# Sums of squares gathered on VectorE for two norms, and two stores to memory cut into sixteen parts each

## Chip, cores and metric

The kernel runs on one core of one Trainium2 chip. The metric is device time in microseconds for one execution of the whole program.

## What is computed

One layer of a hybrid decoder for 256 prompt tokens and 8 x 8 sample tokens (320 in all, model width 2048), all in float32. What matters here:

```python
n = rms_norm(x, norm1_g)              # x / sqrt(mean(x*x) + 1e-6) * gain
p = n @ w_in                          # query, keys, values, gates, shift, merge
# sparse attention on one part of p, an RWKV-7 scan on another
m = sigmoid(g_a) * (o_att @ w_a) + sigmoid(g_b) * (y_rw @ w_b)
h = x + m @ w_out
y = h + conv_ffn(rms_norm(h, norm2_g))   # gated, causal convolution of width 3
```

Outputs are y for both groups, the new key and value rows, the sample window cache shifted by eight rows, and the recurrent, shift and convolution states.

## The kernel before

Activations are held with features on the 128 partitions and the 320 tokens along the row: `xT` has 16 tiles of 128x320 for the width of 2048. A float32 product is made from rounded high and low parts in three passes of TensorE (`three_passes`, L340). Weights come in granules of 128 x (4 x 256), 512 KB: SP loads a granule (`Parts.load`, L218), ScalarE rounds it to the high part (`round`, L224), VectorE subtracts to get the low part (`cut`, L228), and TensorE makes 24 products with it. There are four slots. Load j waits for cut j - 4, rounding j waits for its load and for TensorE to be done with granule j - 4. The program is a row of blocks written out by hand. In each, every engine runs its own list in order and meets the others by semaphores; all five engines meet at the block's end.

Three blocks are touched.

`load_and_norm` loads x, transposes it on TensorE (L455), copies each tile to `xT` on ScalarE (L438), squares it on VectorE (L471), and sums the squares over the partitions by a product with a matrix of ones (L459), accumulated over the sixteen tiles. ScalarE takes the root (L440), VectorE the reciprocal (L473). The squares have two buffers, so square k waits for sum k - 2 (`summed_each`). The sums are written behind all transposes in TensorE's list.

`project_qkv` normalises (`norm_parts`, L356 and L361, high part on ScalarE, L376) and runs 44 granules of `w_in` in eleven groups. POOL clears a corner of a tile (L612), stores `xT` to `x_kept` (L613), waits for all sixteen low parts, stores them to `n_lo_kept` (L615), and waits for both. SP's list issues, right behind the load of granule 12, eight copies of 1008 KB from the old window cache to the new one (L526), memory to memory, and then the load of granule 13. After the last granule SP stores the new rows. `x_kept` is read again in `merge`, `n_lo_kept` in a later projection.

`project_out` multiplies by `w_out` in 32 granules. After each four granules, a half turn, VectorE adds two result tiles to `xT` (`add`, L2551). After the last products TensorE transposes 88 small tiles of the convolution state (L2536), which ScalarE copies out (L2595), and then sums the squares of sixteen tiles (L2541), which VectorE makes (L2574) with the same two buffers. ScalarE's root is at L2597 and VectorE's reciprocal at L2576. ScalarE loads its table for the root behind the copies. The feed-forward block begins behind it.

Of the kernel before, what the change touches and what calls it, by code (L numbers as in the profile page):

```python
# [16 lines left out]
ALU = mybir.AluOpType  # L17
# [228 lines left out]
def _layer(nc, a, o, top):  # L246
# [152 lines left out]
    def load_and_norm():  # L399
        w = Carve(work)  # L400
        xin = w(3, DM)
        vrow = w(P)
        crow = w(4, P)
        sq = w(2, NT)
        rms = w(NT)
        grow = w(4 * HD)
        vec_in, x_in = sem("vec_in"), sem("x_in")
        vec_t, vec_got, x_t, x_got = sem("vec_t"), sem("vec_got"), sem("x_t"), sem("x_got")
        squared, summed, rooted, inverted = (sem(f"n1_{n}") for n in ("squared", "summed", "rooted", "inverted"))
        with nc.Block() as block:  # L410
            @block.sync
            def _(sp):
                sp.dma_start(cst[:, :], a["shape_constants"]).then_inc(const_in, 16)
                for t, (t0, n) in enumerate(TOK):
                    src = a["x_prompt"][0, t0:t0 + n, :] if t < 2 else a["x_sample"].rearrange("b t d -> (b t) d")
                    sp.dma_start(xin[0:n, t, :], src).then_inc(x_in, 16)

                sp.wait_ge(x_in, 48)
                for g in range(4):
                    parts.load(sp, 0, g, a["w_in"].rearrange("l (k p) c -> p (l k) c", p=P)[:, 4 * g:4 * g + 4, 0:256])  # L420

            @block.scalar
            def _(act):
                for name, (r0, n) in VEC.items():
                    act.dma_start(vrow[r0:r0 + n, :], a[name].rearrange("l (t p) -> (l t) p", p=P)).then_inc(vec_in, 16)
                cw = a["conv_w"].rearrange("l w (t p) -> (l w) t p", p=P)
                for j in range(3):
                    act.dma_start(crow[0:88, j, :], cw[j]).then_inc(vec_in, 16)
                act.dma_start(crow[0:88, 3, :], a["conv_b"].rearrange("l (t p) -> (l t) p", p=P)).then_inc(vec_in, 16)
                act.dma_start(grow[0:1, 0:HD], a["q_gain"]).then_inc(vec_in, 16)  # L430
                act.dma_start(grow[0:1, HD:4 * HD], a["k_gains"].rearrange("l a d -> l (a d)")).then_inc(vec_in, 16)
                act.wait_ge(vec_t, 1)
                nc.scalar.copy(vecs[:, :], bank[7][:, 0:NVEC]).then_inc(vec_got, 1)
                nc.scalar.copy(conv[:, :, :], bank[6][:, 0:352].rearrange("p (a b) -> p a b", b=88)).then_inc(vec_got, 1)
                nc.scalar.copy(gains[:, :, :], bank[5][:, 0:256].rearrange("p (a b) -> p a b", b=HD)).then_inc(vec_got, 1)
                for k in range(KD):
                    act.wait_ge(x_t, k + 1)
                    nc.scalar.copy(xT[:, k, :], bank[k % 4][:, 0:NT]).then_inc(x_got, 1)  # L438
                act.wait_ge(summed, 1)
                nc.scalar.activation(rms, bank[4][:, 0:NT], ACT.Sqrt, bias=const("eps")[:, 0:1], scale=1.0 / DM).then_inc(rooted, 1)  # L440

            @block.tensor
            def _(pe):
                pe.wait_ge(const_in, 16)
                pe.wait_ge(vec_in, 16 * (len(VEC) + 6))
                nc.tensor.transpose(bank[7][:, 0:NVEC], vrow[0:NVEC, :], ident[0:NVEC, 0:NVEC])
                for j in range(4):
                    nc.tensor.transpose(bank[6][:, 88 * j:88 * j + 88], crow[0:88, j, :], ident[0:88, 0:88])
                nc.tensor.matmul(bank[5][:, 0:256], const("ones")[0:1, :], grow[0:1, :], start=True, stop=True).then_inc(vec_t, 1)
                pe.wait_ge(x_in, 48)  # L450
                for k in range(KD):
                    if k >= 4:
                        pe.wait_ge(x_got, k - 3)
                    for t, (t0, n) in enumerate(TOK):
                        last = nc.tensor.transpose(bank[k % 4][:, t0:t0 + n], xin[0:n, t, k * P:(k + 1) * P], ident[0:n, 0:n])  # L455
                    last.then_inc(x_t, 1)
                for k in range(KD):
                    pe.wait_ge(squared, k + 1)
                    last = nc.tensor.matmul(bank[4][:, 0:NT], const("ones"), sq[:, k % 2, :], start=k == 0, stop=k == KD - 1)  # L459
                    last.then_inc(summed_each, 1)  # L460
                pe.wait_ge(summed_each, KD)
                pe.sem_inc(summed, 1)

            @block.vector
            def _(dve):
                parts.start_split(dve)
                for k in range(KD):
                    dve.wait_ge(x_got, k + 1)
                    if k >= 2:
                        dve.wait_ge(summed_each, k - 1)  # L470
                    nc.vector.tensor_tensor(sq[:, k % 2, :], xT[:, k, :], xT[:, k, :], ALU.mult).then_inc(squared, 1)  # L471
                dve.wait_ge(rooted, 1)
                nc.vector.reciprocal(rstd1, rms).then_inc(inverted, 1)  # L473

# [8 lines left out]
    def project_qkv():  # L483
# [16 lines left out]
        with nc.Block() as block:  # L500
# [108 lines left out]
            @block.gpsimd  # L609
            def _(pool):  # L610

                nc.gpsimd.memset(pkv[64:P, 2, :], 0.0).then_inc(cleared, 1)  # L612
                pool.dma_start(x_kept, xT[:, :, :]).then_inc(low_out, 16)  # L613
                pool.wait_ge(lowered, KD)
                pool.dma_start(low_dram, nL[:, :, :]).then_inc(low_out, 16)  # L615
                pool.wait_ge(low_out, 32)

            @block.vector
            def _(dve):
# [1866 lines left out]
    def project_out():  # L2486
        added = sem("wo_added")
        squared, summed, rooted, inverted = sem("wo_squared"), sem("wo_summed"), sem("wo_rooted"), sem("wo_inverted")
        rows_in, rows_t, rows_got = sem("up_rows_in"), sem("up_rows_t"), sem("up_rows_got")
        high, low = sem("wo_high"), sem("wo_low")  # L2490
        rows = [work[0:2 * DB, 7680:11776], work[0:2 * DB, 11776:15872], later[0:2 * DB, :]]
        GROUPS = (32, 32, 24)
        v = Carve(work, 0)
        sq, rms = v(2, NT), v(NT)
        mH_parts = [overlay("m_hi_a", "work", 0, [P, 8, NT]), overlay("m_hi_b", "work", 15872, [P, 8, NT])]
        mH = [mH_parts[k // 8][:, k % 8, :] for k in range(KD)]
        mL = overlay("m_lo", "work", mT_at, [P, KD, NT])
# [4 lines left out]
        with nc.Block() as block:  # L2502
# [8 lines left out]
            def _(pe):  # L2511
# [22 lines left out]
                for g, n in enumerate(GROUPS):  # L2534
                    for t in range(n):
                        last = nc.tensor.transpose(bank[4 + g][:, 16 * t:16 * t + 16], rows[g][:, t * P:(t + 1) * P], ident[0:2 * DB, 0:2 * DB])  # L2536
                last.then_inc(rows_t, 1)
                pe.wait_ge(added, KD + 4)
                for k in range(KD):
                    pe.wait_ge(squared, k + 1)  # L2540
                    nc.tensor.matmul(bank[0][:, 0:NT], const("ones"), sq[:, k % 2, :], start=k == 0, stop=k == KD - 1).then_inc(summed, 1)  # L2541

            @block.vector
            def _(dve):
                dve.sem_inc(added, 4)

                def add(i, u):
                    parts.done(dve, i * 8, 4 * u + 3)
                    for h in range(2):
                        x = xT[:, ds(i * 4 + (2 * u + h), 1), :].rearrange("p a t -> p (a t)")  # L2550
                        nc.vector.tensor_tensor(x, x, bank[2 * u + h][:, 0:NT], ALU.add).then_inc(added, 1)  # L2551

                def turn(i, first):
                    for u in range(2):
                        for q in range(4):
                            if first and u == 0:
                                for k in range(4 * q, 4 * q + 4):
                                    dve.wait_ge(high, k + 1)
                                    nc.vector.tensor_tensor(mL[:, k, :], mT[:, k, :], mH[k].bitcast(F32), ALU.subtract).then_inc(low, 1)
                            parts.cut(dve, i * 8, 4 * u + q)  # L2560
                        if u:
                            add(i, 0)
                        elif not first:
                            add(i - 1, 1)

                turn(0, True)
                with dve.Fori(1, 4) as i:
                    turn(i, False)
                add(3, 1)
                dve.wait_ge(added, KD + 4)  # L2570
                for k in range(KD):
                    if k >= 2:
                        dve.wait_ge(summed, k - 1)
                    nc.vector.tensor_tensor(sq[:, k % 2, :], xT[:, k, :], xT[:, k, :], ALU.mult).then_inc(squared, 1)  # L2574
                dve.wait_ge(rooted, 1)
                nc.vector.reciprocal(rstd2, rms).then_inc(inverted, 1)  # L2576

# [1 line left out]
            def _(act):  # L2579
# [13 lines left out]
                act.wait_ge(rows_t, 1)  # L2593
                for g, n in enumerate(GROUPS):
                    nc.scalar.copy(prev[:, 32 * g:32 * g + n, :], bank[4 + g][:, 0:16 * n].rearrange("p (a b) -> p a b", b=16)).then_inc(rows_got, 1)  # L2595
                act.wait_ge(summed, KD)
                nc.scalar.activation(rms, bank[0][:, 0:NT], ACT.Sqrt, bias=const("eps")[:, 0:1], scale=1.0 / DM).then_inc(rooted, 1)  # L2597

    project_out()
# [401 lines left out]
```

## Time and profile before

| | us |
|---|---|
| median of 3 runs | 2813.65 (2812.25 to 2819.71) |
| the profiled execution's own time | 2813.26 |
| its span, first to last instruction | 2811.4 |
| TensorE busy | 2517.0 |
| VectorE busy | 1418.7 |
| ScalarE busy | 1015.6 |
| POOL busy | 469.9 |

Times in the rows are microseconds from the span's start. PE is TensorE, PEld its weight loads, DVE VectorE, ACT ScalarE, SP SyncE; a q behind a name is the engine's queue. A timeline row gives start, duration, engine, line, operation, tile written and tiles read, how many such instructions were merged, and in brackets the idle time before it with what ended it. A row of merged instructions covers the stretch from the first to the last. The mean granted clock over the span is 0.918, where 1.00 is 2.4 GHz and 0.50 is 1.2 GHz. The clock's first change in the trace is at 49.4 us, so for the time before that the clock column says nothing.

### The profile page before, as it was taken

The page shows a single profiled execution, that of the slowest core. Times are in us where ns is not written, and L with a number is a line of the kernel's source. Part 1 is how long each engine was busy: PE and PEld are TensorE (multiplying, and loading weights), DVE is VectorE, ACT ScalarE, POOL GpSimd, SP SyncE. Part 2 cuts the span into 40 slices and gives each one's busy share as a digit, 9 for nine tenths or more (in the row PEclk, how much of TensorE's full clock was granted, in tenths as well). Part 3 has the DMA queues.
Part 4 walks back from the last instruction along what each step waited for, and adds up shares of the span by engine and source line. Part 5 has one row for each costly group of instructions (what it writes and reads, how often), then busy time and mean ns, then how long its engine had stood idle before and what let it go on. Part 6 is the DMA issues. An engine that isn't in the chain of part 4 may idle for free. (4 is left out here: it accounts for less than half of the span.)

```text
span 2811.4 us, 60420 instructions
## 1 busy us (share of the span) xinstructions
PE 2517.0 (90%) x23034; PEld 2241.8 (80%) x23034; DVE 1418.7 (50%) x2701; ACT 1015.6 (36%) x1985; POOL 469.9 (17%) x649
## 2 busy tenths in 40 slices
PE   6897895887799699999998979899999999999898
PEld 3895673444798477777776979799999999999898
DVE  4553441343354366666654544476666433666532
ACT  3333332444333433333332433244443322444332
POOL 0000006663000344343442000000000000000000
PEclk9996556898899799999999989899999999999999
DMA  4843005885653233332333755244443444444453
GB/s 150 282 143 117 0 0 185 302 288 203 200 150 84 56 76 79 75 79 73 75 75 93 242 141 159 64 154 151 151 150 120 151 149 137 149 146 147 129 158 105
DMA packets 369884, 379.05 MB, mean 135 GB/s; under 512 B 37626, under 2 KB 329549, under 8 KB 368409
## 3 DMA queue, kind: packets, MB, share of 16 engines
q1 hardware_dynamic: 363956, 358.77, 41.9%
q0 software_dynamic: 1296, 13.11, 1.2%
q10 hardware_dynamic: 4438, 4.40, 0.6%
q8 instruction: 144, 2.36, 0.3%
q14 instruction: 50, 0.41, 0.0%
HBM read 356.53 MB, written 27.94 MB: 137 GB/s over the span
## 5 line engine op out<-in xcount | busy, mean ns | idle before, releaser
L228 DVE TENSOR_TENSOR ffn_lo<-ffn_raw,ffn_hi 128x1024 fp32r<-128x1024 f32 x264 | 319.4, 1223 | 367.0 <-ACT ffn_hi L224 366.8
L224 ACT CAST ffn_hi<-ffn_raw 128x1024 fp32r<-128x1024 f32 x264 | 275.5, 1048 | 558.4 <-PE banks L340 522.3
L340 PE MATMUL banks<-n_hi,ffn_hi 128*128 128x320 f32 x1408 | 437.5, 311 | 15.7 <-DVE ffn_lo L228 15.7
L340 PE MATMUL banks<-n_lo_ffn,ffn_hi 128*128 128x320 f32 x1408 | 436.5, 310 | 0.0
L340 PE MATMUL banks<-n_hi,ffn_lo 128*128 128x320 f32 x1408 | 436.3, 310 | 0.0
L340 PEld LDWEIGHTS banks<-n_hi,ffn_hi 128*128 128x128 f32 x1408 | 265.5, 189 | 17.0 <-issue 16.9
L340 PEld LDWEIGHTS banks<-n_lo_ffn,ffn_hi 128*128 128x128 f32 x1408 | 265.6, 189 | 0.0
L340 PEld LDWEIGHTS banks<-n_hi,ffn_lo 128*128 128x128 f32 x1408 | 265.6, 189 | 0.0
L340 PE MATMUL banks<-g_hi,ffn_hi 128*128 128x320 f32 x704 | 220.4, 313 | 13.5 <-DVE ffn_lo L228 13.5
L2143 POOL TENSOR_TENSOR gate_low<-work,gate_high 128x512 fp32r<-128x512 f32 x128 | 169.0, 1321 | 329.1 <-ACT gate_high L2024 329.0
L340 PE MATMUL banks<-g_lo,ffn_hi 128*128 128x320 f32 x704 | 219.4, 312 | 0.0
L340 PE MATMUL banks<-g_hi,ffn_lo 128*128 128x320 f32 x704 | 219.3, 312 | 0.0
L340 PE MATMUL banks<-n_hi,gate_high 128*128 128x320 f32 x512 | 188.8, 369 | 5.0 <-ACT work L2029 4.2
L340 PE MATMUL banks<-n_hi,gate_low 128*128 128x320 f32 x512 | 159.3, 311 | 0.0
L340 PE MATMUL banks<-n_lo_shift,gate_high 128*128 128x320 f32 x512 | 159.2, 311 | 0.0
L2769 POOL COPY ffn_work<-ffn_work 128x2 f32<-128x2 f32 x88 | 23.3, 265 | 781.3 <-ACT ffn_work L2740 543.5
L340 PEld LDWEIGHTS banks<-g_hi,ffn_hi 128*128 128x128 f32 x704 | 133.9, 190 | 14.0 <-issue 14.0
L228 DVE TENSOR_TENSOR merge_lo<-merge_raw,merge_hi 128x1024 fp32r<-128x1024 f32 x64 | 78.2, 1224 | 119.8 <-ACT merge_hi L224 118.4
L340 PEld LDWEIGHTS banks<-g_lo,ffn_hi 128*128 128x128 f32 x704 | 134.1, 190 | 0.0
L340 PEld LDWEIGHTS banks<-g_hi,ffn_lo 128*128 128x128 f32 x704 | 133.9, 190 | 0.0
L340 PE MATMUL banks<-n_hi,shift_hi 128*128 128x320 f32 x400 | 124.4, 311 | 8.4 <-DVE shift_lo L228 8.4
L340 PE MATMUL banks<-n_hi,qkv_hi 128*128 128x320 f32 (+1 forms) x336 | 106.3, 317 | 21.6 <-DVE qkv_lo L228 21.6
(443 smaller groups left out, 5611.1 us busy)
## 6 DMA issues: line engine op xcount, KB each, us to landing
ffn_raw<-w_up SPq DMA_DIRECT2D x176, 512.0 KB, 3.6
ffn_raw<-w_down SPq DMA_DIRECT2D x88, 512.0 KB, 3.5
work<-w_in SPq DMA_DIRECT2D x128, 256.0 KB, 2.9
ring_attention<-cache_kv_sel SPq DMA_DIRECT2D x96, 256.0 KB, 4.3
shift_raw<-w_in SPq DMA_DIRECT2D x48, 512.0 KB, 3.6
qkv_raw<-w_in SPq DMA_DIRECT2D x40, 512.0 KB, 4.6
xT<-cache_kv_cmp SPq DMA_DIRECT2D x64, 256.0 KB, 4.1
work<-cache_kv_cmp SPq DMA_DIRECT2D x64, 256.0 KB, 5.2
```

Source lines behind the costliest of these rows:

```text
L224: self.nc.scalar.copy(self.hi[:, j % 4, :, 0:n], self.raw[:, j % 4, :, 0:n]).then_inc(self.rounded, 1)
L228: self.nc.vector.tensor_tensor(self.lo[:, j % 4, :, 0:n], self.raw[:, j % 4, :, 0:n], self.hi[:, j % 4, :, 0:n].bitcast(F32), ALU.subtract ...
L340: ins = nc.tensor.matmul(out, lhs, rhs, start=first and n == 0, stop=last and n == 2)
L2143: nc.gpsimd.tensor_tensor(gate_low[n % 4][:, :, :], gate_raw[n % 4], gate_high[n % 4][:, :, :].bitcast(F32), ALU.subtract).then_inc(gate_c ...
L2769: nc.gpsimd.tensor_copy(dst[:, 0:2], ub[:, u, T:T + 2])
```

## The change

Four things are changed.

In the first norm VectorE squares two tiles in one instruction, adds the two halves, and TensorE sums the eight results.

```diff
-        sq = w(2, NT)
+        sq = w(2, 2, NT)
...
-                for k in range(KD):
-                    pe.wait_ge(squared, k + 1)
-                    last = nc.tensor.matmul(bank[4][:, 0:NT], const("ones"), sq[:, k % 2, :], start=k == 0, stop=k == KD - 1)
+                for k in range(KD // 2):
+                    pe.wait_ge(paired, k + 1)
+                    last = nc.tensor.matmul(bank[4][:, 0:NT], const("ones"), sq[:, k % 2, 0, :], start=k == 0, stop=k == KD // 2 - 1)
                     last.then_inc(summed_each, 1)
...
-                for k in range(KD):
-                    dve.wait_ge(x_got, k + 1)
+                for k in range(KD // 2):
+                    dve.wait_ge(x_got, 2 * k + 2)
                     if k >= 2:
                         dve.wait_ge(summed_each, k - 1)
-                    nc.vector.tensor_tensor(sq[:, k % 2, :], xT[:, k, :], xT[:, k, :], ALU.mult).then_inc(squared, 1)
+                    both = xT[:, 2 * k:2 * k + 2, :]
+                    nc.vector.tensor_tensor(sq[:, k % 2], both, both, ALU.mult).then_inc(squared, 1)
+                    dve.wait_ge(squared, k + 1)
+                    nc.vector.tensor_tensor(sq[:, k % 2, 0, :], sq[:, k % 2, 0, :], sq[:, k % 2, 1, :], ALU.add).then_inc(paired, 1)
```

In the projection POOL stores the low parts tile by tile as they come about, and then `xT` tile by tile, each store awaited before the next is issued.

```diff
-                pool.dma_start(x_kept, xT[:, :, :]).then_inc(low_out, 16)
-                pool.wait_ge(lowered, KD)
-                pool.dma_start(low_dram, nL[:, :, :]).then_inc(low_out, 16)
-                pool.wait_ge(low_out, 32)
+                for k in range(KD):
+                    pool.wait_ge(lowered, k + 1)
+                    pool.dma_start(low_dram[:, k:k + 1, :], nL[:, k:k + 1, :]).then_inc(low_out, 16)
+                    pool.wait_ge(low_out, 16 * k + 16)
+                for k in range(KD):
+                    pool.dma_start(x_kept[:, k:k + 1, :], xT[:, k:k + 1, :]).then_inc(low_out, 16)
+                    pool.wait_ge(low_out, 16 * (KD + k) + 16)
```

In the output projection VectorE squares each pair of result tiles behind the addition that finished it, and adds the pair to a running total; TensorE sums the total alone. VectorE's loop over the four turns is written out.

```diff
-                pe.wait_ge(added, KD + 4)
-                for k in range(KD):
-                    pe.wait_ge(squared, k + 1)
-                    nc.tensor.matmul(bank[0][:, 0:NT], const("ones"), sq[:, k % 2, :], start=k == 0, stop=k == KD - 1).then_inc(summed, 1)
+                pe.wait_ge(gathered, 8)
+                pe.wait_ge(added, KD + 4)
+                nc.tensor.matmul(bank[0][:, 0:NT], const("ones"), total, start=True, stop=True).then_inc(summed, 1)
...
+                def gather(i, u):
+                    both = xT[:, ds(i * 4 + 2 * u, 2), :]
+                    dve.wait_ge(added, i * 4 + (2 * u + 6))
+                    nc.vector.tensor_tensor(sq, both, both, ALU.mult).then_inc(squared, 1)
+                    dve.wait_ge(squared, i * 2 + (u + 1))
+                    nc.vector.tensor_tensor(sq[:, 0, :], sq[:, 0, :], sq[:, 1, :], ALU.add).then_inc(paired, 1)
+                    dve.wait_ge(paired, i * 2 + (u + 1))
+                    dve.wait_ge(gathered, i * 2 + u)
+                    nc.vector.tensor_tensor(total, total, sq[:, 0, :], ALU.add).then_inc(gathered, 1)
+                    dve.wait_ge(gathered, i * 2 + (u + 1))
...
                         if u:
                             add(i, 0)
+                            gather(i, 0)
                         elif not first:
                             add(i - 1, 1)
-
-                turn(0, True)
-                with dve.Fori(1, 4) as i:
-                    turn(i, False)
+                            gather(i - 1, 1)
+
+                nc.vector.memset(total, 0.0).then_inc(cleared, 1)
+                dve.wait_ge(cleared, 1)
+                for i in range(4):
+                    turn(i, i == 0)
                 add(3, 1)
-                dve.wait_ge(added, KD + 4)
-                for k in range(KD):
-                    if k >= 2:
-                        dve.wait_ge(summed, k - 1)
-                    nc.vector.tensor_tensor(sq[:, k % 2, :], xT[:, k, :], xT[:, k, :], ALU.mult).then_inc(squared, 1)
+                gather(3, 1)
```

POOL's list in `project_qkv` before; `qkv_low_out` counts the stores' landings, `n1_lowered` the low parts that are ready:

```order
L612 MEMSET work 64x2560
L613 DMA x_kept<-xT 128x5120
L615 DMA n_lo_kept<-n_lo_qkv 128x5120 [waits n1_lowered]
L500 UNCONDITIONAL_BRANCH [waits qkv_low_out]
L738 UNCONDITIONAL_BRANCH [waits barrier_Pool_Activation_PE_DVE_SP_gather]
```

and of the change:

```order
L615 MEMSET work 64x2560
L618 DMA n_lo_kept<-n_lo_qkv 128x320 [waits n1_lowered]
L618 DMA n_lo_kept<-n_lo_qkv 128x320 [waits n1_lowered,qkv_low_out] x15
L621 DMA x_kept<-xT 128x320 [waits qkv_low_out] x16
L503 UNCONDITIONAL_BRANCH [waits qkv_low_out]
```

The two stores have become 32, the low parts stand ahead of `xT`, and from the second on each waits for the one before it.

VectorE's list at the end of `project_out` before; `merge_lo` is the low part of a weight granule, `wo_summed` counts TensorE's sums:

```order
L2551 TENSOR_TENSOR xT<-xT,banks 128x320 [waits parts_used]
L2551 TENSOR_TENSOR xT<-xT,banks 128x320
L2574 TENSOR_TENSOR work<-xT 128x320 [waits wo_added]
L2574 TENSOR_TENSOR work<-xT 128x320
L2574 TENSOR_TENSOR work<-xT 128x320 [waits wo_summed] x14
L2576 RECIPROCAL oT<-work 128x320 [waits wo_rooted]
```

and of the change, from the last granule's cuts on:

```order
L228 TENSOR_TENSOR merge_lo<-merge_raw,merge_hi 128x1024 [waits parts_rounded] x3
L2559 TENSOR_TENSOR xT<-xT,banks 128x320 [waits parts_used]
L2559 TENSOR_TENSOR xT<-xT,banks 128x320
L2564 TENSOR_TENSOR gated_rows<-xT 128x640 [waits wo_added]
L2566 TENSOR_TENSOR gated_rows<-gated_rows 128x320 [waits wo_squared]
L2569 TENSOR_TENSOR oT<-oT,gated_rows 128x320 [waits wo_gathered,wo_paired]
L2559 TENSOR_TENSOR xT<-xT,banks 128x320 [waits parts_used,wo_gathered]
L2559 TENSOR_TENSOR xT<-xT,banks 128x320
L2564 TENSOR_TENSOR gated_rows<-xT 128x640 [waits wo_added]
L2566 TENSOR_TENSOR gated_rows<-gated_rows 128x320 [waits wo_squared]
L2569 TENSOR_TENSOR oT<-oT,gated_rows 128x320 [waits wo_gathered,wo_paired]
L2594 RECIPROCAL oT<-work 128x320 [waits wo_rooted,wo_gathered]
```

The sixteen squares at the end are gone; three instructions stand behind each of the eight pairs of additions, two of which are shown.

## Rows read from the trace of the kernel before

**Rows 1.** The page: span, and busy time of each engine.
```profile
span 2811.4 us, 60420 instructions
PE 2517.0 (90%) x23034; PEld 2241.8 (80%) x23034; DVE 1418.7 (50%) x2701; ACT 1015.6 (36%) x1985; POOL 469.9 (17%) x649
```

**Rows 2.** Timeline of the first norm, 33 to 47 us.
```profile
33.04 13.51 PE L459 MATMUL banks<-work,cst 128*128 128x320 f32 x32
34.59 0.49 DVE L471 TENSOR_TENSOR work<-xT 128x320 f32<-128x320 f32 x1 [13.28 <-PE banks L459]
35.65 0.49 DVE L471 TENSOR_TENSOR work<-xT 128x320 f32<-128x320 f32 x1 [0.57 <-PE banks L459]
...
44.66 1.03 DVE L471 TENSOR_TENSOR work<-xT 128x320 f32<-128x320 f32 x2 [0.43 <-PE banks L459]
...
46.68 0.53 ACT L440 ACTIVATE work<-banks,cst 128x320 f32<-128x320 f32 x1 [11.80 <-PEq L462]
```

**Rows 3.** Timeline of VectorE in the projection: a wider instruction of its kind.
```profile
94.12 0.96 DVE L632 TENSOR_TENSOR work<-work 128x768 f32<-128x768 f32 x1
```

**Rows 4.** Timeline of the projection, 69 to 118 us: VectorE, ScalarE, SP, TensorE.
```profile
69.76 4.63 DVE L228 TENSOR_TENSOR qkv_lo<-qkv_raw,qkv_hi 128x1024 fp32r<-128x1024 f32 x4 [0.46 <-ACT qkv_hi L224]
...
80.03 1.05 ACT L224 CAST qkv_hi<-qkv_raw 128x1024 fp32r<-128x1024 f32 x1 [7.46 <-DMA qkv_raw<-w_in]
...
115.20 1.04 ACT L224 CAST qkv_hi<-qkv_raw 128x1024 fp32r<-128x1024 f32 x1 [20.43 <-DMA qkv_raw<-w_in]
...
85.37 5.05 SPq L526 DMA_DIRECT2D out_kv_win_sample<-cache_kv_win  x8
...
117.55 0.63 PE L340 MATMUL banks<-n_hi,qkv_hi 128*128 128x320 f32 x1 [9.66 <-DVE qkv_lo L228]
```

**Rows 5.** POOL's two stores in the timeline; transfers with KB each, us to landing.
```profile
51.84 0.68 POOL L613 DMA_DIRECT2D x_kept<-xT  x1
69.61 0.54 POOL L615 DMA_DIRECT2D n_lo_kept<-n_lo_qkv  x1 [17.09 <-DVE n_lo_qkv L361]
...
qkv_raw<-w_in SPq DMA_DIRECT2D x40, 512.0 KB, 4.6
...
gate_kept<-work SPq DMA_DIRECT2D x32, 160.0 KB, 2.8
...
x_kept<-xT POOLq DMA_DIRECT2D x1, 2560.0 KB, 9.8
n_lo_kept<-n_lo_qkv POOLq DMA_DIRECT2D x1, 2560.0 KB, 9.0
...
oT<-att_kept POOLq DMA_DIRECT2D x1, 1280.0 KB, 7.0
```

**Rows 6.** Timeline of SP: the next block's first transfer.
```profile
233.49 1.41 SPq L681 DMA_DIRECT2D work<-w_cmp  x2
```

**Rows 7.** Timeline of the second norm, 1796 to 1827 us.
```profile
1796.94 0.88 DVE L2551 TENSOR_TENSOR xT<-xT,banks 128x320 f32<-128x320 f32 x2 [10.97 <-PE banks L340]
...
1805.80 1.28 ACT L2597 ACT_TABLE_LOAD   x1
1817.58 0.53 ACT L2597 ACTIVATE work<-banks,cst 128x320 f32<-128x320 f32 x1 [10.50 <-PE banks L2541]
...
1804.21 13.33 PE L2541 MATMUL banks<-work,cst 128*128 128x320 f32 x32
1826.80 0.61 PE L340 MATMUL banks<-n_hi,ffn_hi 128*128 128x320 f32 x1 [9.26 <-DVE ffn_lo L228]
```

**Rows 8.** Windows: length, busy by engine, granted clock, DMA share, GB/s.
```profile
1804.00:1807.00 3.00, 3.00 (x8) 1.97 (x8) 0.74 (x2) 2.66 (x4) 0.00 (x0) 0.50 0.00 0
...
1827.00:1829.00 2.00, 2.00 (x8) 2.00 (x9) 1.93 (x5) 0.92 (x2) 0.00 (x0) 0.50 1.00 310
```

**Rows 9.** The output projection: one window, and a cut of VectorE in the timeline.
```profile
1700.00:1797.00 97.00, 97.00 (x664) 96.81 (x662) 35.77 (x40) 25.30 (x24) 0.00 (x0) 1.00 0.37 115
...
1752.27 1.23 DVE L228 TENSOR_TENSOR merge_lo<-merge_raw,merge_hi 128x1024 fp32r<-128x1024 f32 x1 [2.29 <-ACT merge_hi L224]
```

More of the change, by code:

```diff
@@ L408, in load_and_norm @@
         vec_t, vec_got, x_t, x_got = sem("vec_t"), sem("vec_got"), sem("x_t"), sem("x_got")
-        squared, summed, rooted, inverted = (sem(f"n1_{n}") for n in ("squared", "summed", "rooted", "inverted"))
+        squared, paired, summed, rooted, inverted = (sem(f"n1_{n}") for n in ("squared", "paired", "summed", "rooted", "inverted"))
         with nc.Block() as block:
@@ L456, in _ @@
                     last.then_inc(x_t, 1)
-                for k in range(KD):
-                    pe.wait_ge(squared, k + 1)
-                    last = nc.tensor.matmul(bank[4][:, 0:NT], const("ones"), sq[:, k % 2, :], start=k == 0, stop=k == KD - 1)
+                for k in range(KD // 2):
+                    pe.wait_ge(paired, k + 1)
+                    last = nc.tensor.matmul(bank[4][:, 0:NT], const("ones"), sq[:, k % 2, 0, :], start=k == 0, stop=k == KD // 2 - 1)
                     last.then_inc(summed_each, 1)
-                pe.wait_ge(summed_each, KD)
+                pe.wait_ge(summed_each, KD // 2)
                 pe.sem_inc(summed, 1)
@@ L2490, in project_out @@
         high, low = sem("wo_high"), sem("wo_low")
+        paired, gathered, cleared = sem("wo_paired"), sem("wo_gathered"), sem("wo_cleared")
         rows = [work[0:2 * DB, 7680:11776], work[0:2 * DB, 11776:15872], later[0:2 * DB, :]]
@@ L2493, in project_out @@
         v = Carve(work, 0)
-        sq, rms = v(2, NT), v(NT)
+        rms = v(NT)
+        sq = pr.rearrange("p a b t -> p (a b t)")[:, 512:512 + 2 * NT].rearrange("p (a t) -> p a t", t=NT)
+        total = oflat[:, 1728:1728 + NT]
         mH_parts = [overlay("m_hi_a", "work", 0, [P, 8, NT]), overlay("m_hi_b", "work", 15872, [P, 8, NT])]
@@ L2595, in _ @@
                     nc.scalar.copy(prev[:, 32 * g:32 * g + n, :], bank[4 + g][:, 0:16 * n].rearrange("p (a b) -> p a b", b=16)).then_inc(rows_got, 1)
-                act.wait_ge(summed, KD)
+                act.wait_ge(summed, 1)
                 nc.scalar.activation(rms, bank[0][:, 0:NT], ACT.Sqrt, bias=const("eps")[:, 0:1], scale=1.0 / DM).then_inc(rooted, 1)
```

## The prediction

> **What bounds the kernel now.** I read the page first. TensorE is busy for 90% of the span [rows 1], so time goes only where it waits or where its own work shrinks. The chain of waits on the page ends in the feed-forward products and says nothing of the three places edited, so I went on to the timeline, engine by engine, around each of them, and to the DMA issues.
>
> The first norm: TensorE's sixteen sums of squares run from 33.04 for 13.51 us; VectorE's squares alternate with them, because there are two buffers, and the root on ScalarE starts only at 46.68 [rows 2]. All other engines stand in that stretch. The projection's block: TensorE stops once, for 9.66 us before 117.55, since weight granule 13 lands so late that ScalarE's rounding idles 20.43 us until 115.20 [rows 4]. The second norm: the sums take TensorE from 1804.21 for 13.33 us, and ScalarE, ready since the end of its table load (1805.80 + 1.28 = 1807.08), starts the root at 1817.58 [rows 7]. Between the norms' places TensorE is the bound: in the output projection it is busy 97 of 97 us [rows 9].
>
> **First norm, an edit that does less than it seems.** Now VectorE squares two tiles in one instruction and adds the halves, and TensorE sums eight tiles instead of sixteen. Pairs 0 and 1 come about while the transposes run, but pair 2 needs sum 0 to be done, and the sums stand behind all sixteen transposes in TensorE's queue. So VectorE again waits until 34.59 [rows 2], with six pairs to go. A square of 128x640 lies between 0.49 us at 320 columns [rows 2] and 0.96 at 768 [rows 3]: 0.49 + 0.47 x 320/448 = 0.83. With the add of 0.49 and two gaps of 0.03 to 0.07 a pair is 1.38 to 1.46; I take 1.40. A sum's 1.07 (34.59 to 35.65, the slow spacing) is less, so VectorE sets the pace: 34.59 + 6 x 1.40 = 43.0. Before, the last square ended at 44.66 + 1.03 = 45.69 and the root began 0.99 later. With the same tail the gain is 2.7; if the single last sum still runs at the slow spacing, 0.4 to 0.5 less. I take **2.6 us**, bounds 2.0 and 3.2. The normalisation behind it is paced by VectorE and ScalarE and moves as a whole.
>
> **The two copies to memory.** Removed: two POOL transfers of 2560 KB, issued at 51.84 and 69.61, landing 9.8 and 9.0 us after [rows 5]. Added: 32 transfers of 160 KB, each awaited before the next; first the low parts, as they come about, then xT. Only POOL waits on them, and behind it stands nothing but the block's end, at which all engines meet; the next block's first transfer is at 233.49 [rows 6].
> Price of a slice: no row has a small transfer on POOL's queue. Nearest is a store of the very same 160 KB from SP's queue, 2.8 us [rows 5]; with POOL's issue of about 0.6, 3.4. The upper end is POOL's shortest, 7.0 us for 1280 KB [rows 5]. I take 3.4 in quiet stretches and about 5 while the loads compete (their median is 4.6), mean 4.2: 32 x 4.2 = 134, so POOL is done at about 51.8 - 2.6 + 134 = 183, 45 us ahead of the block's end. Own cost: nothing, covered by the rest of the projection. The cover is gone at a mean of (227.9 - 49.2) / 32 = 5.6 us, where 227.9 is the block's end with both gains of this block.
> The Trainium skill speaks against such a cut: "DMA: Bandwidth & Descriptors", section "Measured (HBM→SBUF, 128 partitions, SWDGE, issued from GpSimd)", wants at least 1 MiB per transfer. By the fit in its section on the anatomy of a POOL transfer, about 2.0 us fixed plus the bytes, 32 slices would take an estimated 76 us instead of some 16; were they on the path the kernel would lose about 60 us by it.
>
> **What the split frees.** The 2560 KB at 69.61 stood before the weight loads. The cuts of granules 3 to 6 end between 71.0 and 74.4 (69.76, 4.63 for four), each releases a load, yet rounding 7 waited for its load until 80.03 [rows 4]. Without the large transfer the load lands in the median 4.6 [rows 5], at about 75.5. TensorE takes 24 products per granule; at 97 us for 664 records that is 3.5 us [rows 9]. It finishes granule 3 at 74.5 and granule 4 at 78.0. Rounding 8 needs granule 4's slot, so it runs at 78.1, its cut ends at 80.4, which releases load 12 and right behind it SP's eight window copies of 1008 KB. They were issued at 85.37 [rows 4]; now at about 80.8, 4.6 us earlier. Load 13 stands behind them in SP's queue: 115.20 - 85.37 = 29.8 us for 8.26 MB and four loads, 347 GB/s. In that stretch some six slices squeeze in, 1.0 MB, up to 2.8 us at this rate. So granule 13 lands 1.8 to 4.6 us sooner. I take **3.0 us**. The bounds are 0 and 9.7, the whole stop.
>
> **Second norm.** VectorE now gathers during the output projection: per pair a square (0.83), an add (0.49) and an add to the total (0.49), some 1.9 us eight times, 15 us in all. Seven of them lie in VectorE's idle time: it has 97 - 35.8 = 61 us free there, 2.29 before every cut, and cuts run three granules (10 us) ahead of TensorE [rows 9]. Each gather stands behind its add, so the banks come free as before; the next cut and, behind that, the next load are late by 1.9 us at most. Unrolling the loop costs nothing I can find. The last pair is added at 1796.94 + 0.88 [rows 7] and gathered by 1799.8, under TensorE's 88 transposes of conv state rows, which end at 1804.21. One sum follows, 1.07 at slow clock plus 0.3 to finish, 1805.6. Now ScalarE is the last: copies of the rows until 1805.8, table load until 1807.08. The root starts there instead of at 1817.58: **10.5 us**. Bounds 9.0 (the total late, or the load behind the sum) and 10.6.
> The clock: 0.50 when the sums begin and again at the first feed-forward products, 1826.80 to 1829 [rows 8]. It had fallen in the idle stretch before them, and the new kernel idles there at least as long, so that slow start stays; it is covered by VectorE's norm anyway, whose granules come every 5.1 us for 3.5 us of products.
>
> **Sum.** 2.6 + 3.0 + 10.5 = 16.1. Against the profiled execution's 2813.26 (span 2811.4 and 1.9 around it; 0.4 under the median of three, 2813.65) this gives 2797.2, forecast **2797 us**. 0.3%, 8.4 us, is what a measurement of this kernel can tell from no change.
>
> **Rivals.**
> (1) POOL keeps the projection's block open. Place: its last wait before the block's end. For it: POOL's own rows are slow, 7.0 us for half a copy, and in the stretch of the window copies a slice shares the engines with far larger pieces. Against: the same size takes 2.8 from SP, and DMA has room in most of the block. It decides from 5.6 us per slice; from 6.1 the kernel is slower than before (49.2 + 32 x 6.1 = 244, where 233.49 + 10.5 is even), from 6.4 visibly. At 7.0 the block ends at 273: 39.8 later, less 10.5: 2843 us. The Trainium skill's section "Queues, rings and completion order" (DMA: Bandwidth & Descriptors) lets each DMA engine take its queues in turn, a packet at a time; by that a small slice waits a turn behind each large window copy, but its queue is not held for all of them. Chance 9%, half of it visible as slower.
> (2) Granule 13 lands no sooner: slices and copies share the same engines, total bytes before it fall too little, or small pieces slow the stream. Then only the norms gain, 13.1: 2800; at worst 3 us more, 2803. For it: DMA is what limits there. Against: its 2560 KB were ahead of the loads. Chance 18%.
> (3) The stop of TensorE goes away altogether: 2.6 + 9.7 + 10.5 = 22.8, 2790.5. Needs granule 13 by about 105.5; the copies alone forbid most of it. Chance 5%.
> (4) The second norm keeps part of its time, since the root waits for something not seen before (the gathered total, a later table load): 8 us less gain, 2805. Chance 4%.
>
> **Numbers.** Forecast 64%. Range 2789 to 2804: it takes in (2), (3) and the bounds of the norms, and leaves out (1) and most of (4). Faster 0.89 (forecast, 2, 3, half of 4), same 0.06 (the rest of 4 and the part of 1 near break-even), slower 0.05.
>
> **What would show it.** In the profile after: root of the first norm at 44.0 to 44.5; eight sums, the third not before 34.5; SP's window copies issued at about 78 (80.8 - 2.6); ScalarE's long wait ending near 109.6 and TensorE's stop near 6.6 us; POOL's last slice landing near 183, at any rate before SP's last stores; one sum in the second norm, and a table load right ahead of the root, with reciprocal some 10.5 us closer to the last product. Products in the output projection stay 97% to 100% busy. Wrong would be: a block end set by POOL; DVE's cuts late in the output projection; a wait of ScalarE for the total.

## The result, and the profile after

The changed kernel takes 2807.18 us (median of 13 runs, 2799.21 to 2810.79) against 2819.45 for the kernel before (13 runs, 2812.25 to 2826.01): ratio 0.9956, 95% interval 0.9946 to 0.9965, some 12.4 us faster, between 9.9 and 15.2. The forecast said 2797, 16.1 less than the profiled execution. The way was right; the time lies outside the range of 2789 to 2804.

```profile
span 2805.4 us, 60346 instructions
PE 2505.4 (89%) x22988; PEld 2238.0 (80%) x22988; DVE 1430.4 (51%) x2710; ACT 1014.3 (36%) x1985; POOL 484.7 (17%) x679
```

That is the page of the changed kernel. The span fell by 6.0 us, yet the edited stages alone gained more, as the next views show. First the timeline of the first norm (VectorE, TensorE, ScalarE):

```profile
23.91 0.49 DVE L474 TENSOR_TENSOR work<-work 128x320 f32<-128x320 f32 x1
34.99 0.83 DVE L472 TENSOR_TENSOR work<-xT 128x640 f32<-128x640 f32 x1 [10.59 <-PE banks L459]
35.85 0.49 DVE L474 TENSOR_TENSOR work<-work 128x320 f32<-128x320 f32 x1
36.26 0.82 DVE L472 TENSOR_TENSOR work<-xT 128x640 f32<-128x640 f32 x1
...
42.16 0.49 DVE L474 TENSOR_TENSOR work<-work 128x320 f32<-128x320 f32 x1
44.20 2.15 DVE L476 RECIPROCAL oT<-work 128x320 f32<-128x320 f32 x1 [1.55 <-ACT work L440]
...
42.71 0.81 PE L459 MATMUL banks<-work,cst 128*128 128x320 f32 x2 [0.46 <-DVE work L474]
...
43.64 0.53 ACT L440 ACTIVATE work<-banks,cst 128x320 f32<-128x320 f32 x1 [8.37 <-PEq L462]
```

The second pair is done at 24.40, and then VectorE stands still for 10.59 us: pair 2, the third, waits for a sum that stands behind the transposes. From there VectorE has no gap, a pair each 1.26 us, and TensorE waits 0.46 before each sum. The root begins at 43.64 instead of 46.68 [rows 2].

The projection, in the timelines of POOL, SP, ScalarE and TensorE:

```profile
48.81 0.68 POOL L618 DMA_DIRECT2D n_lo_kept<-n_lo_qkv  x1
51.32 0.54 POOL L618 DMA_DIRECT2D n_lo_kept<-n_lo_qkv  x1 [1.83 <-DVE n_lo_qkv L361]
...
82.39 0.53 POOL L618 DMA_DIRECT2D n_lo_kept<-n_lo_qkv  x1 [3.44 <-DMA n_lo_kept<-n_lo_qkv]
104.35 0.53 POOL L618 DMA_DIRECT2D n_lo_kept<-n_lo_qkv  x1 [21.43 <-DMA n_lo_kept<-n_lo_qkv]
...
177.13 0.54 POOL L621 DMA_DIRECT2D x_kept<-xT  x1 [1.81 <-DMA x_kept<-xT]
...
78.22 6.78 SPq L529 DMA_DIRECT2D out_kv_win_sample<-cache_kv_win  x8
...
229.87 1.41 SPq L687 DMA_DIRECT2D work<-w_cmp  x2
...
110.75 1.04 ACT L224 CAST qkv_hi<-qkv_raw 128x1024 fp32r<-128x1024 f32 x1 [19.02 <-DMA qkv_raw<-w_in]
...
113.11 0.63 PE L340 MATMUL banks<-n_hi,qkv_hi 128*128 128x320 f32 x1 [8.25 <-DVE qkv_lo L228]
```

SP issues the window copies at 78.22 instead of 85.37, but from there to granule 13's landing it is 32.5 us, where it was 29.8 [rows 4]. TensorE's stop is 8.25 us, 1.4 less. The block ends at 229.87 instead of 233.49 [rows 6]: 3.62 sooner, 3.04 of it because the reciprocal of the norm came sooner. POOL issues its last store at 177, far ahead of that end. One small store, issued at 82.39, was 21.96 us from its issue to the next one's, beside the window copies.

The second norm, VectorE, TensorE, ScalarE and SP:

```profile
1791.62 0.82 DVE L2564 TENSOR_TENSOR gated_rows<-xT 128x640 f32<-128x640 f32 x1
...
1802.63 0.89 DVE L2559 TENSOR_TENSOR xT<-xT,banks 128x320 f32<-128x320 f32 x2 [9.14 <-PE banks L340]
...
1804.94 0.49 DVE L2569 TENSOR_TENSOR oT<-oT,gated_rows 128x320 f32<-128x320 f32 x1
1811.91 2.15 DVE L2594 RECIPROCAL oT<-work 128x320 f32<-128x320 f32 x1 [6.48 <-ACT work L2615]
...
1808.40 1.44 PE L2549 MATMUL banks<-oT,cst 128*128 128x320 f32 x2
...
1808.51 1.46 ACT L2613 COPY oT<-banks 128x512 f32<-128x512 f32 x3 [18.98 <-PE banks L2545]
1809.98 1.28 ACT L2615 ACT_TABLE_LOAD   x1
1811.28 0.53 ACT L2615 ACTIVATE work<-banks,cst 128x320 f32<-128x320 f32 x1
...
1814.33 35.93 SPq L218 DMA_DIRECT2D ffn_raw<-w_up  x14
```

The total is ready at 1805.43, three microseconds before TensorE has time for it. ScalarE goes from the copies to the table load to the root without a gap: it is what comes last now. From the last addition to the root are 8.65 us, where they were 20.64 [rows 7].

In the output projection TensorE stays full, as in [rows 9], while VectorE's busy share rises from 37% (35.8 of 97 us) to 52% (46.7 of 90). The gathers are covered. The window's columns are those of [rows 8]:

```profile
1700.00:1790.00 90.00, 90.00 (x616) 90.00 (x615) 46.68 (x56) 27.25 (x26) 0.00 (x0) 1.00 0.45 142
```

So the edited places gained 3.0, 0.6 and 11.9 us, 15.5 together, in a span that shrank by 6.0: 9.5 us were lost where nothing was edited. SP's timeline has the recurrence between its first state load and the merge block's first weights; here in the changed kernel:

```profile
921.80 1.31 SPq L1683 DMA_DIRECT2D ring_recurrence<-state_wkv  x2
...
1544.99 1.09 SPq L218 DMA_DIRECT2D merge_raw<-w_branch_b  x2
```

and in the profile of before:

```profile
927.79 1.32 SPq L1677 DMA_DIRECT2D ring_recurrence<-state_wkv  x2
...
1538.28 1.08 SPq L218 DMA_DIRECT2D merge_raw<-w_branch_b  x2
```

623.2 us in the changed kernel, 610.5 before. That is 12.7 us against the change, partly made up elsewhere. Either the change gives time back there (theory B), or this stage differs from one execution to the next and the two profiles happened to fall far apart (theory A).

### The profile page after: what moved, and what is told of

Same layout as the page of the kernel before. It is cut to its first block and busy times, and to the rows that moved or that the text cites. A ratio compares the mean times of both kernels' runs of the same rounds, so it can differ in the third digit from the quotient of the medians.

```text
span 2805.4 us, 60346 instructions
## 1 busy us (share of the span) xinstructions
PE 2505.4 (89%) x22988; PEld 2238.0 (80%) x22988; DVE 1430.4 (51%) x2710; ACT 1014.3 (36%) x1985; POOL 484.7 (17%) x679
## 5 line engine op out<-in xcount | busy, mean ns | idle before, releaser
L1112 POOL TENSOR_TENSOR xT<-xT,work 128x512 f32<-128x512 f32 x64 | 79.3, 1270 | 266.5 <-issue 192.4
```

The costliest lines, as they stand in the source:

```text
L1112: last = nc.gpsimd.tensor_tensor(x, x, wcmp.unsqueeze(2).to_broadcast([P, 2, NKV, HD]), ALU.mult)
```

## The experiments

### Each part alone, and both norms together

Theory A: the three parts act each in its own stage, and what else differs between two profiles is scatter. Theory B: the stages behind give part of a gain back. For the cut copies, theory A says that they are worth little, theory C that they help and were masked by the first norm's part.

Each kernel is the kernel before with one or two of the parts of the diff shown ahead of the prediction: the second norm's, the cut copies', the first norm's, and both norms'.

> Only the second norm's part of the change. Theory A (the three parts act each in its own stage, what else differs between two profiles is scatter of the stages between): from the last addition to the feed-forward block's first load 11 to 12 us less than the 23.6 of before, whole kernel 10.5 to 12 us faster (ratio about 0.996). Theory B (a stage behind gives time back whenever something ahead is shortened): 3 to 6 us faster only, with the recurrence (about 928 to 1538 us) longer than its 610.5 us.

> Only the copies cut into 32 stores, low parts first. Theory A: SP's window copies issued near 81 us instead of 85.4, but granule 13 no more than 2 us sooner than 115.2, block end 233.5 less 0 to 1.5; kernel within 0.1% of before. Theory C (the small stores really help, and something in the first norm's part hid it): granule 13 lands 3 us or more sooner and the block ends at 230.5 or sooner.

> Only the first norm's part. Theory A: reciprocal at 44.2 instead of 47.2, the projection's block ends at 230.5 (3.0 sooner), the kernel 3 us faster, hard to see in the ratio (0.999). Theory B: block end sooner, but no gain in the whole.

> Both norms, the two copies whole as before. Theory A: 13.5 us faster by the stages (ratio about 0.995), as fast as the whole change within 1 us, since the cut copies are worth under 1 us. Theory C: 3 us slower than the whole change. Recurrence between 605 and 625 us in every one of these four by theory A, without order; by theory B longer in all that shorten something before it (second and fourth of the four aside).

Measured, against the kernel before on the same chip; the stages are read from SP's and VectorE's timelines (projection: from the first reciprocal to the next block's first transfer; second norm: from the last addition to the feed-forward block's first load):

| kernel | ratio (95%) | projection | stop of TensorE | recurrence | second norm |
|---|---|---|---|---|---|
| before | | 186.2 | 9.66 | 610.5 | 23.6 |
| second norm only | 0.9954 (0.9937 to 0.9972) | 187.2 | 9.72 | 609.7 | 13.2 |
| cut copies only | 0.9989 (0.9977 to 1.0002) | 183.5 | 6.75 | 615.2 | 23.6 |
| first norm only | 1.0002 (0.9983 to 1.0020) | 186.6 | 10.10 | 614.6 | 23.6 |
| both norms | 0.9955 (0.9939 to 0.9972) | 186.9 | 9.28 | 623.8 | 11.8 |
| whole change | 0.9956 (0.9946 to 0.9965) | 185.7 | 8.25 | 623.2 | 11.7 |

The second norm carries the gain: 0.46%, 13 us (8 to 18), alone. The first norm brought its reciprocal from 47.2 to 43.8 and the block's end to 230.4. That does not show in its ratio: the interval spans 10 us, and as well as a gain of 3 us it allows none. The cut copies, alone, do more in the block than theory A expected, and just what the prediction had said, though their ratio too is not clear of 1. TensorE's row in that kernel is

```profile
114.26 0.64 PE L340 MATMUL banks<-n_hi,qkv_hi 128*128 128x320 f32 x1 [6.75 <-DVE qkv_lo L228]
```

a stop 2.9 us shorter, and a block end at 230.4 as theory C had it. In the pair of profiles with the first norm in place too, the cut takes only 1.0 off the stop (9.28 to 8.25) and 1.2 off the projection. That reads as if the first norm's part hid the gain, but it is not so. Two kernels further on (the sum ahead, the running total) keep the first norm's part, the cut and the eight window copies in a row, and their stops are short again. TensorE's rows in them, and in a second profile of the changed kernel:

```profile
112.38 0.63 PE L340 MATMUL banks<-n_hi,qkv_hi 128*128 128x320 f32 x1 [6.85 <-DVE qkv_lo L228]
...
107.13 0.64 PE L340 MATMUL banks<-n_hi,qkv_hi 128*128 128x320 f32 x1 [6.98 <-DVE qkv_lo L228]
...
112.56 0.64 PE L340 MATMUL banks<-n_hi,qkv_hi 128*128 128x320 f32 x1 [8.18 <-DVE qkv_lo L228]
```

Over all profiles with the window copies in a row, the stop is 9.3 to 10.1 us in the five without the cut, and 6.75 to 8.25 in the five with it, the one with POOL held back left aside. The projection is 185.8 to 187.2 us in the first five, 186.5 in the mean, and 183.5 to 186.0 in the others, 184.7 in the mean. So the cut is worth some 1.9 us in the block, 0.5 to 3 in a single profile, and still 1.8 in the mean of those that have the first norm's part (two without the cut, four with it).

### Before and after once more

The same two kernels, no edit, for a second profile of each.

> The kernel before once more, for its stages alone. Theory A (stages between are scattered from execution to execution): the recurrence, from its first state load to the merge block's first weight load, is not 610.5 us again but lies anywhere from 605 to 625. Theory B (the recurrence answers to what was shortened ahead of it): 609 to 612 again.

> The changed kernel once more, for its stages alone. Theory A: the recurrence anywhere from 605 to 625 us; theory B: 622 to 625 again. Both: first norm's reciprocal at 44 us and 11 to 12 us from the last addition to the feed-forward block's first load.

In the second profile of before SP's rows are

```profile
925.55 1.31 SPq L1677 DMA_DIRECT2D ring_recurrence<-state_wkv  x2
...
1545.40 1.08 SPq L218 DMA_DIRECT2D merge_raw<-w_branch_b  x2
```

and in that of the changed kernel

```profile
926.79 1.32 SPq L1683 DMA_DIRECT2D ring_recurrence<-state_wkv  x2
...
1541.03 1.08 SPq L218 DMA_DIRECT2D merge_raw<-w_branch_b  x2
```

619.9 and 614.2 us. Now the kernel before is the slower one in this stage, and theory B, which wanted 609 to 612 again, has fallen. Over the fourteen profiles of this study, none of which edits the recurrence, it takes 609.7 to 623.8 us; the first profile of before has the second shortest. Its total, 2813.26, is at the low end of the 13 runs, and the second profile's 2819.51 is near their median. The edited stages nearly repeat: reciprocal at 43.7, stop 8.18, and 13.1 us for the second norm, 1.4 more than in the first profile. This pair of profiles has 13.6 us of gain in the edited stages, where the first had 15.5; the ratio's 12.4 us (9.9 to 15.2) agrees with the one and just misses the other.

A wider test of theory B is to set each kernel's ratio against what its edited stages gained (the projection's block end and the second norm). With the window copies spread, below, it is 26.6 us by the stages and 25 to 35 by the ratio; with the sum ahead 17.8 and 16 to 25; with the running total 21.7 and 14 to 25; with all three 31.4 and 25 to 36. No kernel's stages gained more than 0.3 us beyond what its ratio's interval allows. A give-back of a microsecond or two could still hide in these intervals.

### Window copies spread

```diff
-                    if g == 12:
-                        for b in range(DB):
-                            sp.dma_start(...)
+                    if g >= 12 and g % 4 == 0:
+                        b = g // 4 - 3
+                        sp.dma_start(...)
```

> The changed kernel with one window copy behind each of the loads 12, 16, ... 40 instead of eight behind load 12. If the eight copies in front of load 13 make TensorE's stop (theory A), the stop of 8.2 us is under 1 us and the projection's block ends at 220 to 222 instead of 229.9; kernel 8 to 9 us faster than the change. If total DMA demand of the block makes it (theory D), the stop is only spread over later granules and the block ends within 2 us of 229.9.

2794.31 us, ratio to before 0.9894 (0.9877 to 0.9910). No idle row of TensorE is left near 100 us; its waits from 46 to 232 us are down from 20.1 to 11.8 us, of which 9.2 is the block's first. In this row stand the total, the number of waits, and the longest:

```profile
PE banks L340 <- DVE qkv_lo L228: 11.8, 3, 9.2
```

```profile
218.76 1.41 SPq L687 DMA_DIRECT2D work<-w_cmp  x2
```

The block ends 11.1 us sooner than in the change, more than the stop of 8.25, and a little sooner than the 220 to 222 expected. Most of the rest is the slow clock behind the stop. In the ten microseconds from 113 the changed kernel and this one have

```profile
113.00:123.00 10.00, 9.89 (x53) 9.89 (x54) 8.63 (x15) 5.28 (x10) 1.06 (x2) 0.75 0.69 200
...
113.00:123.00 10.00, 10.00 (x72) 9.99 (x71) 6.96 (x10) 3.73 (x8) 1.08 (x2) 1.00 0.90 325
```

At the granted clock of 0.75 TensorE did 53 products where it did 72 at 1.00; 19 products are 2.6 us at the full pace, an estimate from these two rows. Theory A: it is the eight copies in a row ahead of load 13. The block's total demand on the DMA engines is no limit.

By the two ratios this kernel is 17.5 us faster than the change, by the block 11. The four runs don't settle that: against the one run of the changed kernel on the same chip, 2804.59, it is 10.3 us.

### The sum of the second norm ahead of the transposes

```diff
+                    if g == 0:
+                        pe.wait_ge(gathered, 8)
+                        pe.wait_ge(added, KD + 4)
+                        nc.tensor.matmul(bank[0][:, 0:NT], const("ones"), total, start=True, stop=True).then_inc(summed, 1)
...
+                act.wait_ge(summed, 1)
+                nc.scalar.activation(rms, bank[0][:, 0:NT], ACT.Sqrt, ...).then_inc(rooted, 1)
                 act.wait_ge(rows_t, 1)
```

(their old places are removed.)

> The changed kernel with the one sum of the second norm between the first and the second group of state-row transposes, and ScalarE's root ahead of its copies. If ScalarE's copies and table load set the root's start (my reading of the change), the reciprocal starts about 5 us after the last addition instead of 9.3, and the block ends about 2 us sooner, now with ScalarE's copies (9.7 instead of 11.7 from the last addition). If the sum itself is late (gathered total), the reciprocal does not move.

2802.57 us, ratio 0.9929 (0.9912 to 0.9945). In its timeline VectorE, then ScalarE:

```profile
1794.29 0.89 DVE L2560 TENSOR_TENSOR xT<-xT,banks 128x320 f32<-128x320 f32 x2 [9.14 <-PE banks L340]
...
1798.62 2.15 DVE L2595 RECIPROCAL oT<-work 128x320 f32<-128x320 f32 x1 [1.53 <-ACT work L2613]
...
1797.99 0.53 ACT L2613 ACTIVATE work<-banks,cst 128x320 f32<-128x320 f32 x1 [15.49 <-PE banks L2549]
1803.22 1.46 ACT L2616 COPY oT<-banks 128x512 f32<-128x512 f32 x3 [4.71 <-PE banks L2545]
```

The reciprocal stands 4.33 us behind the last addition instead of 9.28. So ScalarE's copies and table load did set the root's start in the change. The stage itself is 10.6 us, 1.1 shorter, since the copies now end it. The ratio is 7.6 us better than the change's, more than the edited stage shows: the stop is 6.85 in this profile, and the rest lies within the two intervals.

### A running total in the first norm

```diff
-                for k in range(KD // 2):
-                    pe.wait_ge(paired, k + 1)
-                    last = nc.tensor.matmul(bank[4][:, 0:NT], const("ones"), sq[:, k % 2, 0, :], ...)
+                pe.wait_ge(taken1, KD // 2)
+                nc.tensor.matmul(bank[4][:, 0:NT], const("ones"), tot, start=True, stop=True).then_inc(summed, 1)
...
-                    if k >= 2:
-                        dve.wait_ge(summed_each, k - 1)
...
+                        nc.vector.tensor_tensor(tot, tot, half, ALU.add).then_inc(taken1, 1)
```

> The changed kernel with a running total in the first norm too, and one sum on TensorE. If what keeps the first norm is that the third pair waits for a sum behind all transposes, VectorE now keeps pace with the transposes (1.9 us per pair against 1.8), and the reciprocal starts at 38 to 39 us instead of 44.2: 5 to 6 us sooner, block end of the projection as much. If VectorE's own work keeps it, no sooner than 43.

2801.94 us, ratio 0.9932 (0.9913 to 0.9950).

```profile
36.85 0.49 DVE L474 TENSOR_TENSOR work<-work 128x320 f32<-128x320 f32 x1
39.50 2.15 DVE L479 RECIPROCAL oT<-work 128x320 f32<-128x320 f32 x1 [2.15 <-ACT work L441]
```

The reciprocal is at 39.50, 4.7 sooner although the input came 0.9 later in this run (first square at 22.08, in the change 21.22). It ends the projection's block 6.1 us sooner (223.8), since TensorE's stop too is shorter in this profile, 6.98. What kept the first norm was the sum behind all transposes, as the prediction had it.

### POOL held back beside the window copies

```diff
                 for k in range(KD):
+                    if k == 8:
+                        pool.wait_ge(parts.used, 17 + parts.SLOTS)
                     pool.wait_ge(lowered, k + 1)
```

> The changed kernel, POOL holding stores 9 to 32 back until TensorE has finished granule 16, so that none lies beside the window copies. If the small stores are what makes the copies longer (32.5 us from their issue to granule 13's landing, 30.4 in the kernel with whole copies and both norms), granule 13 lands about 30 us after their issue, at 108 to 109, and TensorE's stop is 6 us. If not, 110 to 111 as in the change. POOL ends near 210, still before the block's end.

2806.47 us, a single execution. The window copies were issued at 79.7 in this run and granule 13 came at 110.7, 31.0 us later; the waits from 60 to 220 us say

```profile
PE banks L340 <- DVE qkv_lo L228: 9.0, 3, 6.8
```

6.8 us of stop against 8.2 in the change: between what I expected if the small stores are the reason (30 and 6) and if not. Taken alone this says that the small stores account for 1.5 of the 2.7 us by which the stretch had grown. It doesn't stand beside the other profiles. Three kernels in which small stores do lie beside the window copies (the cut alone, the sum ahead, the running total) have the same stretch, 31.0, 31.1 and 31.3 us, and the same stop, 6.75 to 6.98; the changed kernel has 32.5 in both of its profiles. With both stores whole it was 29.4 to 29.9 in three profiles with the old first norm, 31.3 and 30.5 in two with the new. So it is not shown that they lengthen the copies, and why the changed kernel's stretch is the longest stays open.

### All three, with and without the cut

> The changed kernel with all three: window copies spread, sum of the second norm ahead, running total in the first. By the stages 11 + 1.5 + 5.5 us faster than the change, ratio to before 0.989 - 0.0025 = 0.987 or 0.986.

> As the kernel with all three additions, but the two copies to memory whole as before. If cutting them matters only through the window copies' place, the same as the kernel with all three within 2 us; if it keeps the loads free, 2 to 4 us slower, with waits of TensorE between 70 and 100 us.

With cut copies 2789.37 us (ratio 0.9892, 0.9874 to 0.9910), with whole ones 2791.35 (0.9901, 0.9884 to 0.9917): both beat the change and the kernel before, and neither beats the other. The projection takes 174.7 and 175.0 us. Once the window copies are spread, cutting the two stores is worth nothing that can be seen. The expectation of 0.986 to 0.987 for the first was too good and lies just outside its interval. In the projection the parts did add up (its block ends at 213.6 instead of 229.9, 16.3 sooner, where 11.1 and 6.1 had been seen singly). The second norm took 10.6 us with whole copies, as with the sum ahead alone, but 12.1 with cut ones, where TensorE's clock fell two microseconds behind the last addition's start (0.54 in 1785 to 1787 us) and its transposes took longer. In the ratios the parts didn't add up: with the spread copies alone it was 0.9894 already, from four runs.

## Why the prediction was wrong where it was

**The base.** The step that failed is the sum's: "against the profiled execution's 2813.26 ... this gives 2797.2". That execution, and two of the three runs shown with it, lay low; the median of the three, 2813.65, would have served no better. Thirteen runs have their median at 2819.45, and the difference of 6 us comes from stages the change does not touch, the recurrence first (610.5 us in that profile, 619.9 in the second one of before, up to 623.8 in others). With 2819.45 as base the same sum gives 2803.4, and the range, moved as far, is 2795 to 2810 and holds the 2807.18. My range had no term for it, though the one fact at hand, runs from 2812.25 to 2819.71, showed a scatter of 7.5 us. The base is 6 of the 10 us between the forecast and the result. The other 4 are the gain itself, 12.4 measured for 16.1 forecast. The freed loads, below, are 1 to 2.4 of them; the rest is not located, and lies within the ratio's interval.

**The freed loads: 3.0 us forecast, 0.6 to 1.2 measured in the changed kernel, 1.9 in the mean of all profiles.** The chain was right up to SP: the window copies went out at 78.22, forecast 78. The term mis-sized is the stretch behind: 32.5 us from there to granule 13's landing in place of 29.8, at the bad end of what I had allowed (2.8 lost). TensorE's stop was 8.25 us instead of the 6.6 forecast. In three other kernels with the cut it was what the prediction said (6.75 to 6.98). That six small stores would squeeze in was wrong: only three were issued in the first 32 us behind the window copies' issue, and one of them took 22. Of the 1.4 us of shorter stop another 0.8 was lost before the block's end, nearly all of it to the clock: behind the stop it was slow for longer than before. The same ten microseconds in the profile of before are

```profile
117.00:127.00 10.00, 9.45 (x55) 9.45 (x56) 8.63 (x15) 6.09 (x10) 0.00 (x0) 0.83 0.65 199
```

At the full pace of 7.2 products per us TensorE would have done 68 in its 9.45 busy us, and 71 in the 9.89 of the changed kernel's row above. It did 55 and 53, so 1.8 us went to the slow clock before and 2.5 after, an estimate from these rows.

**First norm: 2.6 forecast, 3.0 measured.** The input came 0.4 us later in the changed kernel's profile (its sums start at 33.44, not 33.04), so the stage itself gained 3.4, over the bound of 3.2. The size varies: from the first transpose to the reciprocal it is 28.0 to 28.8 us in four profiles with the old norm and 25.4 to 26.9 in seven with the new, 2.5 apart in the mean. Pair 2 waited until 34.99, and a pair took 1.26, not 1.40, because the next instruction starts before the one before it is over (35.85 + 0.49 is 36.34, and the next begins at 36.26).

**Second norm: 10.5 forecast.** 11.9 in one profile and 10.5 in the other of the changed kernel, 10.4 with this part alone. The 10.5 is what the prediction's reading gives, with ScalarE's table load coming last. The 1.4 more came from TensorE's 88 transposes, 7.4 us before, in the second profile after and with this part alone, but 5.9 in the first profile after. There the clock fell later: it was 1.00 until 1807, 4.5 us behind the first transpose at 1802.46. Before it was 0.71 over 1799 to 1801 and 0.50 from 1801, 4.2 us behind the first at 1796.83. So that part of the gain is luck of the execution.

```profile
1804.00:1807.00 3.00, 3.00 (x51) 3.00 (x50) 1.36 (x3) 0.00 (x0) 0.00 (x0) 1.00 0.02 5
1807.00:1809.00 2.00, 2.00 (x19) 1.86 (x19) 0.00 (x0) 0.49 (x2) 0.00 (x0) 0.62 0.00 0
```

This is the changed kernel's clock under the transposes and the sum; [rows 8] has the end of the same stretch of before at 0.50. The slow start of the feed-forward products was there again, behind 10.72 us of idle TensorE instead of 9.26 [rows 7], and the feed-forward part to the end takes 991.1 us against 990.8, so it cost nothing more, as said.

**The rivals.** POOL did not keep the block open: its last store was issued at 177.13, forecast end 183, with a mean of 4.1 us per store, forecast 4.2. That the mean came so near is partly luck: one store took 22, and without it the mean is 3.5. That one did wait behind large copies, about as long as the slowest of them took from issue to landing, 24.4 us. Rival 2, granule 13 no sooner, describes the changed kernel's stop halfway: the granule came 1.4 us sooner than the norm alone accounts for. The measured saving, 12.4 us, is close to its 13.1, but that is luck too, as the edited stages gained 15.5 and 13.6. Its reason, that the small stores and the copies share the engines, is not shown by the held-back POOL. Rival 3's size was reached only by spreading the copies. Rival 4 did not come about: the total was ready three microseconds before it was needed, and the root stood right behind the table load.

## What to carry to other kernels

A forecast in absolute microseconds inherits the luck of the one execution that it starts from: take the scatter of the shown runs into the range. A median of three would not have helped here, one of thirteen would. Look at what stands in the same queue ahead of the transfer that is awaited: eight large copies in a row cost 11 us, and moving them apart did more than cutting other transfers into small ones. Read a gain of a microsecond or two from several profiles: one pair of profiles here made the first norm's part hide the cut's gain, one run made small stores lengthen the copies, and other profiles bore out neither. When a sum is shortened, ask what the next engine in line still has to do before it can take the result; here its copies and its table load, and then the place of the sum among older work, were worth another few microseconds.

## What the runs showed of the hardware

A store of 160 KB on POOL's queue, 2.3 to 6.3 us from its issue to the next in the rest of the block in the changed kernel's first profile, took 20 to 22 us beside eight memory-to-memory copies of 1008 KB on SP's queue, in all five profiles in which one stood there (19.83 to 21.57 us of waiting). I had expected 5. The Trainium skill ("DMA: Bandwidth & Descriptors", "Anatomy of one DMA — SWDGE (gpsimd) path") puts such a store at about 2.4 us by its fit, an estimate that the quiet rows bear out (issues 2.34 apart at 134.80 and 137.14) and this one does not.

A stage that the edits never touched, the recurrence, moved by 14 us between executions of like code. The granted clock alone does not account for it: its mean over the stage is 0.96 both in the shortest, 609.7 us, and in the first profile of the changed kernel, 623.2 us, and TensorE is busy for 547.5 and 550.7 us of them. The other 10 us are TensorE's waits. What lengthens these was not found.
